# The state part's unit halves move from two PSUM banks to four, and the sample's small products are placed between half tiles

## The chip, the cores and the metric

The kernel runs on all eight cores of one Trainium2 chip, as the same program with other data. The metric is the device time in microseconds of the slowest core. In the profile PE is TensorE, DVE VectorE, ACT ScalarE, POOL GpSimd and SP SyncE; L1924 is line 1924 of the kernel before. One core holds 128 partitions of SBUF, and eight PSUM banks, numbered 0 to 7, into which PE writes.

## The reference, cut to what matters

One layer of a hybrid encoder, over a prompt of 2048 rows and a sample of 64 rows, D = 1024. A projection of the normed rows gives the operands of a window attention and of a state-space scan; both results are gated, projected and summed. The part that the change touches is the scan (`ssd_scan`), which for a chunk of rows computes

```python
w = jnp.einsum('bcign,bcjgn->bcijg', cm, bm)[..., None] * decay
y = jnp.einsum('bcijgh,bcjghp->bcighp', w, xdt)                      # inside the chunk
states = jnp.einsum('bcjgn,bcjghp->bcghpn', bm, xdt * decay_end[..., None])
h = h * d[..., None, None] + s                                       # from chunk to chunk
y = y + jnp.einsum('bcign,bcghpn->bcighp', cm, h_in) * jnp.exp(acs)[..., None]
y = y + d_skip * xs
```

for 16 heads of 64 in two groups g, with a state of 128 per head.

## The kernel before

Each core owns 256 prompt rows and 8 sample rows (264 columns; activations lie with features on the partitions). It rebuilds the state that enters its rows from all earlier rows (four passes, before the stretch of this change), and then works its own rows through the scan in three **units**: unit 0 and unit 1 are 128 prompt rows each, unit 2 (`u == OT`) is the sample, of which it needs only 8 columns.

A **tile** is one 128x1024 block of weights. Each is loaded by SP into one of four slots (SP waits until the tile four places back is done), split by ACT into a high part (`high_w`, L741), by DVE into a low part (`low_w`, L1164), both three tiles ahead, and multiplied on PE by `project`: for each of eight blocks k three matmuls (L1667 to L1669) of 264 columns. The engines work their instructions in the order in which they are written, and wait on semaphores.

The state part doesn't stand by itself. The list `BESIDE_SSD` has 32 tiles, `za` 0 to 7, then `ga` and `oa` in turn, then `gb`; I call them tile 0 to tile 31. Behind some of them each engine has its **steps** of a unit (`SSD_AT`). Unit 0 begins behind tile 3, unit 1 behind tile 9, unit 2 behind tile 15:

- `start`: PE forms B times C and turns B (`ssd_products`, bank 4) and turns the first half of x (`ssd_turn_x`, bank 3). ACT makes decays of half 0 (`ssd_decays`, L950 and L955). DVE weighs x (`ssd_x`, L1404), masks, and makes the decays' sums of half 1 (`ssd_segs`, L1425).
- `turn`: PE turns the second half of x, into bank 3 again (L1887). DVE weighs it. For unit 2 ACT copies both halves of the turned rows into `x_rows` (`x_mine_rows`, L935), then copies b and c (`ssd_rows`, L977 and L978), and releases PE by them.
- `pick` (unit 2 alone): PE picks the core's 8 columns out of x and c with small matmuls into bank 6 (`pick_mine`, L1895 and L1898). ACT copies them (`mine`).
- `mix`: DVE multiplies decays with the masked products; ACT makes `decay_in`.
- `first` and `second`: the two halves (half 0, half 1) of the unit's output. PE: `ssd_inter` (C times the entering state, bank 6, L1924), `ssd_intra` (inside the chunk, bank 5, L1937), and the new state (bank 7, L1946). DVE: `ssd_y`, that is y1 (reads bank 6, L1445), y2 (reads bank 5, L1448) and four additions (L1452); then `ssd_state` (reads bank 7, L1461). POOL decays the state (L711).

Both halves use the same two banks 6 and 5, so PE waits in the second one until DVE has read them for the first one (`s_y1`, `s_y2`), and for bank 7 until DVE has added the state (`s_state`).

Behind tile 7 the attention's gated rows still need their low part (`low_at`, L1384); tile 9, the first `oa` tile, waits for the last of them (`gated_lo`). DVE makes it at tile 8, behind the step `first` of unit 0 and a `low_w`. Unit 0's `second` stands behind tile 8.

Tiles 22 to 28 have the steps of the gated norm (`gate`, `square`, `mean` at L1952, `root`, `scale`, `low`), behind them come the `ob` and the `out` tiles.

Of the kernel before, what the change touches and what calls it, by code (L numbers as in the profile page):

```python
# [24 lines left out]
P = 128  # L25
D = 1024
KT = D // P
# [3 lines left out]
HEAD = 64  # L31
# [10 lines left out]
BANK = 512  # L42
# [188 lines left out]
def build_program():  # L231
# [239 lines left out]


    SCORED, ATTENDED = (3, 1), 7
    SSD_AT = {}
    for u, first in enumerate((3, 9, 15)):
        steps = {"start": 0, "turn": 1, "mix": 2, "first": 4, "second": 5}
        if u == OT:
            steps = {"start": 0, "turn": 1, "pick": 2, "mix": 3, "first": 5, "second": 6}
        for kind, i in steps.items():
            SSD_AT.setdefault(first + i, []).append((kind, u))  # L480
# [14 lines left out]
    with es, nc.Block() as block:  # L495
# [230 lines left out]
        def _(act):  # L726
# [378 lines left out]
            for i, t in enumerate(BESIDE_SSD):  # L1105
                high_w(AT[t] + AHEAD)
                if t[0] == "za":
                    za_gate(t[1])
                    if t[1]:
                        high_at(t[1] - 1)  # L1110
                if t[0] == "ga":
                    if t[1] == 0:
                        high_at(KT - 1)
                    if t[1] >= 2:
                        act.wait_ge(S["dve_emptied"], EVAC_AT[SEG_AT["oa", t[1] - 2, 0]][1])
                    else:
                        act.wait_ge(S["gated"], KT - 1 + t[1])
                    gate(t, z_gate[:, t[1] % 2, :]).then_inc(S["act_emptied"], 1)
                if t[0] == "gb":
                    gate(t, gate_b[:, t[1], :]).then_inc(S["act_emptied"], 1)  # L1120
                for step in SSD_AT.get(i, ()):
                    kind, u = step
                    if kind == "start":
                        ssd_decays(u, 0)
                    if kind == "turn":
                        if u == OT:
                            x_mine_rows(0)
                            x_mine_rows(1)
                        ssd_rows(u)
                        ssd_decays(u, 1)  # L1130
                    if kind == "pick":
                        mine()
                    if kind == "mix":
                        ssd_into(u)
                    if kind == "square":
                        for f in range(KT):
                            y_square(f)
                    if kind == "root":
                        y_roots()
                    if kind == "scale":  # L1140
                        for f in range(KT):
                            y_high(f)
# [7 lines left out]
        def _(dve):  # L1150
# [287 lines left out]
            def ssd_y(u, g):  # L1438
                r, n, _, c = unit(u)
                i = 2 * u + g  # L1440
                x = x_own[:, :, u * P:(u + 1) * P] if u < OT else x_mine
                v = [z[:, 0:BANK].rearrange("p (k n) -> p k n", n=P)[:, :, 0:n] for z in (banks[:, 6, :], banks[:, 5, :])]
                dve.wait_ge(S["s_inter"], i + 1)
                dve.wait_ge(S["s_into"], u + 1)
                dve.tensor_tensor(y_tmp[:, :, 0:n], v[0], decay_in[:, g * 4:(g + 1) * 4, 0:n], ALU.mult).then_inc(S["s_y1"], 1)  # L1445
# [147 lines left out]
            for i, t in enumerate(BESIDE_SSD):  # L1593
# [14 lines left out]
                for step in SSD_AT.get(i, ()):  # L1608
# [11 lines left out]
                        ssd_mix(u)  # L1620
                    if kind in ("first", "second"):
                        g = ("first", "second").index(kind)
                        ssd_y(u, g)
                        ssd_state(u, g)
                    if kind == "gate":
                        for f in range(KT):
                            y_gated(f)
# [19 lines left out]
        def _(pe):  # L1647
# [212 lines left out]
            def ssd_products(u):  # L1860
                r, n, c, _ = unit(u)
                if u:
                    pe.wait_ge(S["s_b_kept"], u)
                    pe.wait_ge(S["s_gb_masked"], u)
                else:
                    pe.wait_ge(S["x_weighed"], len(X_ORDER))
                if u < OT:
                    for g in range(2):
                        pe.matmul(banks[0:r, 4, g * P:g * P + n], b_own[:, g, c:c + r], c_own[:, g, c:c + n],
                                  start=True, stop=True)  # L1870
                else:
                    pe.wait_ge(S["s_y2"], 2 * u)
                    for g in range(2):
                        pe.transpose(banks[0:r, 5, g * P:(g + 1) * P], c_own[:, g, c:c + r], ident)
                for g in range(2):
                    mm = pe.transpose(banks[0:r, 4, (2 + g) * P:(3 + g) * P], b_own[:, g, c:c + r], ident)
                mm.then_inc(S["s_gb"], 1)

            def ssd_turn_x(u, halves):
                r, n, c, _ = unit(u)  # L1880
                for g in halves:
                    if u or g:
                        pe.wait_ge(S["s_xdt"], 2 * u + g)
                    if u == OT and g:
# [2 lines left out]
                        mm = pe.transpose(banks[0:r, 3, k * P:(k + 1) * P], x_own[:, 4 * g + k, c:c + r], ident)  # L1887
                    mm.then_inc(S["s_x_turned"], 1)

            def pick_mine():  # L1890
                pe.wait_ge(S["s_rows"], 2)
                pe.wait_ge(S["s_b_kept"], OT + 1)
                pe.wait_ge(S["s_y1"], 2 * OT)
                for k in range(KT):
                    pe.matmul(banks[:, 6, k * MINE:(k + 1) * MINE], x_rows[0:SAMPLE, k * P:(k + 1) * P], pick,  # L1895
                              start=True, stop=True)
                for g in range(2):
                    mm = pe.matmul(banks[:, 6, (KT + g) * MINE:(KT + g + 1) * MINE], c_rows[0:SAMPLE, g * P:(g + 1) * P], pick,  # L1898
                                   start=True, stop=True)
                mm.then_inc(S["s_picked"], 1)  # L1900
# [9 lines left out]
            def ssd_inter(u, g):  # L1910
# [7 lines left out]
                    pe.wait_ge(S["s_state"], 2 * u - 2 + g + 1)  # L1918
                else:
                    pe.wait_ge(M["state_s_in"], 16)  # L1920
                if i:
                    pe.wait_ge(S["s_y1"], i)
                for k in range(4):
                    mm = pe.matmul(banks[:, 6, k * P:k * P + n], st[:, (4 * g + k) * P:(4 * g + k + 1) * P], queries,  # L1924
                                   start=True, stop=True)
                mm.then_inc(S["s_inter"], 1)

            def ssd_intra(u, g):
                r, n, c, _ = unit(u)
                i = 2 * u + g  # L1930
                pe.wait_ge(S["s_mix_ready"], i + 1)
                if i:
                    pe.wait_ge(S["s_y2"], i)
                for h in range(8):
                    o = slice(h % 2 * HEAD, (h % 2 + 1) * HEAD)
                    f = (8 * g + h) * HEAD
                    mm = pe.matmul(banks[o, 5, h // 2 * P:h // 2 * P + n], xdt[0:r, f:f + HEAD], mix[0:r, 8 * g + h, 0:n],  # L1937
                                   start=True, stop=True)
                mm.then_inc(S["s_intra"], 1)
                pe.wait_ge(S["s_xde"], i + 1)  # L1940
# [72 lines left out]
            for i, t in enumerate(BESIDE_SSD):  # L2013
                if t == ("oa", 0, 0):
                    pe.wait_ge(S["gated_lo"], KT)
                project(t, (at_hi, at_lo) if t[0] == "oa" else None)

                if i == 0:
                    turn(X_ORDER[-2])
# [6 lines left out]
                for step in SSD_AT.get(i, ()):  # L2026
# [4 lines left out]
                    if kind == "turn":  # L2031
                        ssd_turn_x(u, [1])
                    if kind == "pick":
                        pick_mine()
                    if kind == "mix" and u == OT:
                        mine_products()
                    if kind == "first":
                        ssd_inter(u, 0)
                        ssd_intra(u, 0)
                    if kind == "second":  # L2040
                        ssd_inter(u, 1)
                        ssd_intra(u, 1)
                    if kind == "mean":
                        for f in range(KT):
                            y_mean(f)
# [116 lines left out]
```

## Time and profile before

| what | value |
|---|---|
| three runs, us | 661.44, 663.48, 664.70; median 663.48 |
| the profiled execution, us | 661.01; span of its slowest core (core 0) 659.1 |
| spans of the eight cores, us | 659.1, 657.1, 657.9, 651.0, 658.3, 650.5, 654.8, 647.5 |
| PE busy in core 0 | 609.4 us, 92% of the span |
| DVE, ACT, POOL busy | 438.7, 355.0, 75.4 us |

The span runs from a core's first to its last instruction; the profiled execution's time lies 1.9 us above the slowest span. Eight cores do the same work and differ by up to 11.6 us, so a change has to be followed on the cores that are slow, not on core 0 alone. A busy share says little here, for a matmul that runs at the lower clock counts as busy too.

### The profile page before, as it was taken

Reading aid. Unit: us, or ns where it says so; the run is one execution under the profiler, and the core shown is the slowest. Engines: PE = TensorE matmul, PEld = TensorE weight load, DVE = VectorE, ACT = ScalarE, POOL = GpSimd, SP = SyncE. Lnnn points to the kernel's source line nnn. Section 1 sums busy time; section 2 is a strip of 40 time slices with the busy share of each in tenths; the row PEclk is TensorE's granted clock in tenths of the full one; section 3 lists DMA queues with packets and bytes.
Section 4 is the critical chain, followed back from the end, with each engine's and each line's share of the span. In section 5 each row is a group of like instructions: output and inputs, shape, how many; then the busy total and the mean of one; then the engine's idle time right before and its main releaser. Section 6 shows DMA issues by size and latency. Waiting matters only on the chain.

```text
span 659.1 us, 13144 instructions; the slowest of 8 cores (647.5 to 659.1 us)
## 1 busy us (share of the span) xinstructions
PE 609.4 (92%) x4508; PEld 583.2 (88%) x4508; DVE 438.7 (67%) x777; ACT 355.0 (54%) x643; POOL 75.4 (11%) x115
## 2 busy tenths in 40 slices
PE   6999988799999998798899999999997989998797
PEld 5898988689999997798799999899996989998797
DVE  3879888406655577669567885866798773555654
ACT  4568768625665463657265654585483543264431
POOL 0120034401031015000020002000021110000000
PEclk8999999899999999989899999999998998899799
DMA  8654561112322245212152134633341333349453
GB/s 223 190 164 139 173 219 65 66 40 98 121 96 96 97 118 172 99 65 96 33 173 85 65 96 120 174 103 105 124 151 65 129 112 113 106 129 268 140 166 125
DMA packets 30944, 81.07 MB, mean 123 GB/s; under 512 B 3232, under 2 KB 13344, under 8 KB 30880
## 3 DMA queue, kind: packets, MB, share of 16 engines
q1 hardware_dynamic: 27248, 67.60, 32.7%
q0 software_dynamic: 3632, 12.64, 6.5%
q8 instruction: 37, 0.61, 0.4%
q14 instruction: 27, 0.22, 0.1%
HBM read 77.23 MB, written 2.73 MB: 121 GB/s over the span
## 4 chain that ended last, share of the span: by engine, by line
PE 61%; DVE 16%; issue 8%; ACT 8%; DMA 6%; DVEq 1%; ACTq 0%; POOL 0%; SPq 0%; POOLq 0%
PE banks L1667 16%; PE banks L1668 15%; PE banks L1669 15%; DMA w_lo_f<-w_tiles 5%; DVE w_lo L1164 3%; DVE shared L1337 3%; PE banks L1856 3%; PE banks L1843 2%; DVE hp_f L1201 2%; ACT w_hi L741 1%; PE banks L1799 1%; PE banks L1800 1%; ACT shared L803 1%; DMA ho_hi_f<-x_t 1%; DVE shared L1252 1%
## 5 line engine op out<-in xcount | busy, mean ns | idle before, releaser
L1667 PE MATMUL banks<-hp,w_hi 128*128 128x258 f32 (+2 forms) x544 | 168.5, 310 | 4.3 <-DVE w_lo L1164 4.3
L1668 PE MATMUL banks<-hp,w_hi 128*128 128x258 f32 (+2 forms) x544 | 164.9, 303 | 0.0
L1337 DVE SCALAR_TENSOR_TENSOR shared<-shared,params_sb 128x385 f32<-128x385 f32 (+3 forms) x126 | 96.0, 762 | 103.4 <-POOL shared L575 53.7
L1669 PE MATMUL banks<-hp,w_lo 128*128 128x258 f32 (+2 forms) x544 | 164.8, 303 | 0.0
L741 ACT ACTIVATE w_hi<-w_lo_f 128x1024 fp32r<-128x1024 f32 x110 | 115.5, 1050 | 83.5 <-DMA w_lo_f<-w_tiles 83.4
L1164 DVE TENSOR_TENSOR w_lo<-w_lo_f,w_hi 128x1024 fp32r<-128x1024 f32 x103 | 126.9, 1233 | 49.7 <-ACT w_hi L741 48.6
L1667 PE MATMUL banks<-ho_hi,w_hi 128*128 128x264 f32 (+3 forms) x432 | 133.1, 308 | 6.1 <-ACT at_hi_f L912 3.5
L1668 PE MATMUL banks<-ho_lo,w_hi 128*128 128x264 f32 (+3 forms) x432 | 128.3, 297 | 0.0
L1669 PE MATMUL banks<-ho_hi,w_lo 128*128 128x264 f32 (+3 forms) x432 | 128.2, 297 | 0.0
L1667 PEld LDWEIGHTS banks<-hp,w_hi 128*128 128x128 f32 x544 | 104.7, 192 | 5.0 <-issue 4.6
L1668 PEld LDWEIGHTS banks<-hp,w_hi 128*128 128x128 f32 x544 | 104.5, 192 | 0.1
L1669 PEld LDWEIGHTS banks<-hp,w_lo 128*128 128x128 f32 x544 | 104.2, 192 | 0.0
L1667 PEld LDWEIGHTS banks<-ho_hi,w_hi 128*128 128x128 f32 x432 | 83.5, 193 | 9.7 <-issue 9.0
L1668 PEld LDWEIGHTS banks<-ho_lo,w_hi 128*128 128x128 f32 x432 | 83.6, 194 | 0.9 <-issue 0.5
L1669 PEld LDWEIGHTS banks<-ho_hi,w_lo 128*128 128x128 f32 x432 | 83.4, 193 | 0.0
L838 ACT ACTIVATE shared<-banks 128x258 f32<-128x258 f32 (+3 forms) x72 | 30.1, 420 | 77.9 <-PE banks L1669 77.8
L1667 PE MATMUL banks<-at_hi,w_hi 128*128 128x264 f32 x128 | 38.8, 303 | 2.2 <-DVE shared L1502 1.6
L852 ACT ACTIVATE shared<-shared,params_sb 128x385 f32<-128x385 f32 (+3 forms) x42 | 34.6, 823 | 8.4 <-ACT shared L838 7.2
L1668 PE MATMUL banks<-at_lo,w_hi 128*128 128x264 f32 x128 | 37.8, 295 | 0.0
L1669 PE MATMUL banks<-at_hi,w_lo 128*128 128x264 f32 x128 | 37.6, 294 | 0.0
L864 ACT ACTIVATE shared<-shared 128x512 f32<-128x512 f32 (+1 forms) x40 | 22.9, 572 | 19.4 <-DVE shared L1337 19.2
L1856 PE MATMUL banks<-shared 128*128 128x128 f32 x224 | 30.7, 277 | 0.0
(245 smaller groups left out, 892.6 us busy)
## 6 DMA issues: line engine op xcount, KB each, us to landing
w_lo_f<-w_tiles SPq DMA_DIRECT2D x110, 512.0 KB, 3.6
row_tile<-x_rows POOLq DMA_DIRECT2D x10, 512.0 KB, 3.8
hp_f<-x_t SPq DMA_DIRECT2D x2, 1032.0 KB, 12.6
hp_f<-x_t POOLq DMA_DIRECT2D x2, 1032.0 KB, 9.4
hp_f<-acs_dram POOLq DMA_DIRECT2D x2, 1024.0 KB, 11.1
hp_f<-x_t SPq DMA_DIRECT2D x2, 776.0 KB, 6.1
hp_f<-x_t POOLq DMA_DIRECT2D x2, 776.0 KB, 7.5
shared<-x_t SPq DMA_DIRECT2D x1, 1056.0 KB, 13.2
```

What stands on the lines that cost most here:

```text
L741: act.activation(w_hi[:, i % SLOTS, :, :], w_raw[:, i % SLOTS, :, :], ACT.Copy).then_inc(S["w_hi_ready"], 1)
L838: act.activation(pre[:, slot, at:at + n], bank_of(s)[:, 0:n], ACT.Copy).then_inc(S["act_emptied"], 1)
L852: act.activation(acc[:, i % 3, H0:at], pre[:, slot, H0:at], ACT.Identity, bias=conv_wb[:, c, TAPS:TAPS + 1], scale=conv_wb[:, c, H0:TAPS]) ...
L864: last = act.activation(acc[:, i % 3, LEAD:PASS_COLS[p]], acc[:, i % 3, LEAD:PASS_COLS[p]], ACT.Silu)
L1164: dve.tensor_tensor(w_lo[:, i % SLOTS, :, :], w_raw[:, i % SLOTS, :, :], w_hi[:, i % SLOTS, :, :].bitcast(FP32), ALU.subtract).then_inc(S[ ...
L1201: last = dve.scalar_tensor_tensor(h[:, k, :], x[:, k, :], params[:, A_NORM + k:A_NORM + k + 1], mean_place(b)[1], ALU.mult, ALU.mult)
L1337: ins = dve.scalar_tensor_tensor(acc[:, i % 3, H0:n], pre[:, slot, j:n - H0 + j], conv_wb[:, c, j:j + 1], acc[:, i % 3, H0:n], ALU.mult, A ...
L1667: pe.matmul(out, w_hi[:, w, k, :], hi[:, k, :], start=k == 0, stop=False)
L1668: pe.matmul(out, w_hi[:, w, k, :], lo[:, k, :], start=False, stop=False)
L1669: mm = pe.matmul(out, w_lo[:, w, k, :], hi[:, k, :], start=False, stop=k == KT - 1)
L1843: mm = pe.transpose(banks[:, 3, m * P:(m + 1) * P], acc[:, slot, LEAD + m * P:LEAD + (m + 1) * P], ident)
L1856: mm = pe.matmul(banks[:, 5 + i % 2, 0:P], b_tok[:, p % 2, m, g * P:(g + 1) * P], xw[:, i % 2, m, :], start=m == 0, stop=m == PASS_TILES[p ...
```

## The change

1. Half 0 keeps banks 6 and 5; half 1 uses banks 3 and 4, which `ssd_turn_x` and `ssd_products` have left by then. Half 1's waits on `s_y1` and `s_y2` of half 0 go; in their place come waits on `s_xdt` (bank 3 read) and `s_b_kept` (bank 4 read). The next unit's `start` waits for `s_y2` and `s_y1` of this unit's half 1.
2. DVE adds the state before it forms y.
3. For unit 2, ACT copies `x_rows` half 0 in the step `start`, ahead of its decays, instead of in `turn`.
4. For unit 2, `pick_mine` is cut in two (five blocks of x, then three blocks of x and c's two), and its second part, and both halves' `ssd_intra` with the state product, run in the middle of tiles 18, 21 and 22, between blocks 3 and 4 of `project`.

```diff
+    INTER, INTRA = (6, 3), (5, 4)
     SSD_AT = {}
+    HALFWAY = {15 + 3: ("pick", OT), 15 + 6: ("first", OT), 15 + 7: ("second", OT)}
...
                     if kind == "start":
+                        if u == OT:
+                            x_mine_rows(0)
                         ssd_decays(u, 0)
                     if kind == "turn":
                         if u == OT:
-                            x_mine_rows(0)
                             x_mine_rows(1)
                         ssd_rows(u)
                         ssd_decays(u, 1)
...
                         g = ("first", "second").index(kind)
+                        ssd_state(u, g)
                         ssd_y(u, g)
-                        ssd_state(u, g)
...
                 if u:
                     pe.wait_ge(S["s_b_kept"], u)
                     pe.wait_ge(S["s_gb_masked"], u)
+                    pe.wait_ge(S["s_y2"], 2 * u)
...
                 for g in halves:
+                    if u and not g:
+                        pe.wait_ge(S["s_y1"], 2 * u)
...
-            def pick_mine():
+            def pick_mine(part):
                 pe.wait_ge(S["s_rows"], 2)
                 pe.wait_ge(S["s_b_kept"], OT + 1)
-                pe.wait_ge(S["s_y1"], 2 * OT)
-                for k in range(KT):
+                pe.wait_ge(S["s_y1"], 2 * OT - 1)
+                for k in (range(5), range(5, KT))[part]:
                     pe.matmul(banks[:, 6, k * MINE:(k + 1) * MINE], x_rows[0:SAMPLE, k * P:(k + 1) * P], pick,
                               start=True, stop=True)
+                if not part:
+                    return
...
-                if i:
-                    pe.wait_ge(S["s_y1"], i)
+                if g:
+                    pe.wait_ge(S["s_xdt"], i + 1)
+                elif u:
+                    pe.wait_ge(S["s_y1"], i - 1)
                 for k in range(4):
-                    mm = pe.matmul(banks[:, 6, k * P:k * P + n], st[:, (4 * g + k) * P:(4 * g + k + 1) * P], queries,
+                    mm = pe.matmul(banks[:, INTER[g], k * P:k * P + n], st[:, (4 * g + k) * P:(4 * g + k + 1) * P], queries,
                                    start=True, stop=True)
...
-                if i:
-                    pe.wait_ge(S["s_y2"], i)
+                if g:
+                    pe.wait_ge(S["s_b_kept"], u + 1)
+                elif u:
+                    pe.wait_ge(S["s_y2"], i - 1)
...
+                if i in HALFWAY:
+                    project(t, source, ks=range(KT // 2))
+                    kind, u = HALFWAY[i]
+                    if kind == "pick":
+                        pick_mine(1)
+                    else:
+                        ssd_intra(u, ("first", "second").index(kind))
+                    project(t, source, ks=range(KT // 2, KT))
+                else:
+                    project(t, source)
...
                     if kind == "pick":
-                        pick_mine()
+                        pick_mine(0)
...
                     if kind == "first":
                         ssd_inter(u, 0)
-                        ssd_intra(u, 0)
+                        if u < OT:
+                            ssd_intra(u, 0)
```

`second` changes like `first`. `ssd_intra` still holds the state product of bank 7 with its waits (`s_xde`, `s_b_kept`, `s_state`).

## Rows read from the trace of the kernel before

**Rows 1.** The cores: span and mean granted clock of three of them.

```profile
core 0: 659.1 us, clock 0.972
core 2: 657.9 us, clock 0.979
core 4: 658.3 us, clock 0.977
```

**Rows 2.** Timeline of PE, core 0: start, us, what, count; idle before, releaser.

```profile
497.35 1.13 PE L1924 MATMUL banks<-shared,state 128*128 128x128 f32 x8 [2.23 <-DVE shared L1445]
501.19 1.10 PE L1946 MATMUL banks<-shared,hp_f 128*128 128x512 f32 x2 [1.68 <-DVE state L1461]
502.87 0.36 PE L1667 MATMUL banks<-at_hi,w_hi 128*128 128x264 f32 x1 [0.59 <-DVE at_lo L1384]
503.07 0.28 PE L1668 MATMUL banks<-at_lo,w_hi 128*128 128x264 f32 x1
...
538.04 0.60 PE L1887 MATMUL banks<-consts_sb,shared 128*64 128x128 f32 x4 [1.79 <-ACT hp_f L935]
...
541.47 1.95 PE L1895 MATMUL banks<-consts_sb,hp_f 64*128 64x8 f32 x16
```

**Rows 3.** Stretches of core 0, tiles 12, 9, 18, 21: length, PE busy, clock, DMA.

```profile
514.75:517.80 3.05, 3.05 (x28) 1.00 0.54 165
502.87:507.55 4.68, 4.68 (x26) 0.64 0.02 4
543.79:548.52 4.73, 4.73 (x26) 0.64 0.14 55
557.18:561.89 4.71, 4.71 (x28) 0.64 0.16 64
```

**Rows 4.** Timeline of DVE, core 0, units 0 and 1.

```profile
496.52 0.68 DVE L1445 TENSOR_TENSOR shared<-banks,shared 128x512 f32<-128x512 f32 x1
...
498.18 1.93 DVE L1452 SCALAR_TENSOR_TENSOR hp_f<-shared,params_sb 128x128 f32<-128x128 f32 x4
500.35 0.69 DVE L1461 TENSOR_TENSOR state<-state,banks 128x512 f32<-128x512 f32 x1 [0.24 <-DVE hp_f L1452]
...
502.09 0.43 DVE L1384 TENSOR_TENSOR at_lo<-at_lo_f,at_hi 128x264 fp32r<-128x264 f32 x1
...
526.25 1.14 DVE L1452 SCALAR_TENSOR_TENSOR hp_f<-shared,params_sb 128x128 f32<-128x128 f32 x4
```

**Rows 5.** Timeline of POOL, core 0.

```profile
498.63 1.07 POOL L711 TENSOR_TENSOR state<-state,tables 128x512 f32<-128x512 f32 x1 [6.68 <-PE banks L1924]
```

**Rows 6.** Stretches of core 4: length, PE busy, clock, DMA.

```profile
498.00:512.00 14.00, 9.51 (x78) 1.00 0.13 39
536.00:552.00 16.00, 14.13 (x118) 1.00 0.30 100
552.00:572.00 20.00, 20.00 (x151) 0.83 0.33 107
```

**Rows 7.** Timeline of DVE, core 0, unit 2's start and turn.

```profile
535.15 0.68 DVE L1404 TENSOR_TENSOR shared<-banks,tables 64x512 f32<-64x512 f32 x1 [0.31 <-DVE hp_f L1392]
...
537.69 1.21 DVE L1164 TENSOR_TENSOR w_lo<-w_lo_f,w_hi 128x1024 fp32r<-128x1024 f32 x1
538.88 0.68 DVE L1404 TENSOR_TENSOR shared<-banks,tables 64x512 f32<-64x512 f32 x1
```

**Rows 8.** Timeline of ACT, core 0, unit 2's start and turn.

```profile
531.27 1.62 ACT L950 ACTIVATE shared<-hp_f,tables 64x8 f32<-64x8 f32 x8
532.99 0.26 ACT L955 ACTIVATE shared<-shared 64x64 f32<-64x64 f32 x1
536.09 1.06 ACT L741 ACTIVATE w_hi<-w_lo_f 128x1024 fp32r<-128x1024 f32 x1 [2.84 <-DMA w_lo_f<-w_tiles]
...
537.32 0.58 ACT L935 ACTIVATE hp_f<-banks 64x512 f32<-64x512 f32 x1
539.66 0.59 ACT L935 ACTIVATE hp_f<-banks 64x512 f32<-64x512 f32 x1 [1.76 <-DVE shared L1404]
...
540.42 0.37 ACT L978 ACTIVATE hp_f<-banks 64x256 f32<-64x256 f32 x1
```

More of the change, by code:

```diff
@@ L1441, in ssd_y @@
                 x = x_own[:, :, u * P:(u + 1) * P] if u < OT else x_mine
-                v = [z[:, 0:BANK].rearrange("p (k n) -> p k n", n=P)[:, :, 0:n] for z in (banks[:, 6, :], banks[:, 5, :])]
+                v = [banks[:, b, 0:BANK].rearrange("p (k n) -> p k n", n=P)[:, :, 0:n] for b in (INTER[g], INTRA[g])]
                 dve.wait_ge(S["s_inter"], i + 1)
@@ L1871, in ssd_products @@
                 else:
-                    pe.wait_ge(S["s_y2"], 2 * u)
                     for g in range(2):
@@ L1936, in ssd_intra @@
                     f = (8 * g + h) * HEAD
-                    mm = pe.matmul(banks[o, 5, h // 2 * P:h // 2 * P + n], xdt[0:r, f:f + HEAD], mix[0:r, 8 * g + h, 0:n],
+                    mm = pe.matmul(banks[o, INTRA[g], h // 2 * P:h // 2 * P + n], xdt[0:r, f:f + HEAD], mix[0:r, 8 * g + h, 0:n],
                                    start=True, stop=True)
@@ L2015, in _ @@
                     pe.wait_ge(S["gated_lo"], KT)
-                project(t, (at_hi, at_lo) if t[0] == "oa" else None)
+                source = (at_hi, at_lo) if t[0] == "oa" else None
+                if i in HALFWAY:
[8 more added lines that the diff above has]
+                    project(t, source)
                 if i == 0:
@@ L2038, in _ @@
                         ssd_inter(u, 0)
-                        ssd_intra(u, 0)
+                        if u < OT:
+                            ssd_intra(u, 0)
                     if kind == "second":
                         ssd_inter(u, 1)
-                        ssd_intra(u, 1)
+                        if u < OT:
+                            ssd_intra(u, 1)
                     if kind == "mean":
```

## The prediction, made before the changed kernel was run

> **What bounds the kernel now.** I read the spans of the cores first, then PE's timeline through the 32 tiles, then clocks by stretch, then DVE and ACT around each wait of PE. The spans [rows 1] tell that three cores end within 1.2 us of each other, so the result is set by whichever of them the change helps least. In the stretch of the state part PE is what ends last: it waits in only a few places, and those are in units 0 and 2. In unit 0's second half it stands 2.23 us for y1, 1.68 us for the state's addition and 0.59 us for the last low part of the attention [rows 2]; in unit 2 it stands 1.79 us for ACT's copy of the turned rows. The second kind of loss is the clock. A tile takes 3.05 us at a granted clock of 1.00, and 4.68, 4.73, 4.71 us where the mean is 0.64 [rows 3], that is, where a part of it runs at 1.2 and the rest at 2.4 GHz; tile 22 reads as tile 21. Each costs 1.63 to 1.68 us. Ahead of tile 9 PE had stood for the 4.50 us above, with products between; ahead of tile 18 it ran 2.4 us of products of 8 columns (541.47 to 543.79); ahead of tiles 21 and 22 again products of 8 columns. Core 4 differs: its clock is 1.00 around the first two places, and 0.83 over the 20 us of tiles 21 and 22 [rows 6], which is 6.8 us at half clock, the same two drops as in core 0. So the drops at first and second of unit 2 are common, and those at tiles 9 and 18 core 0 pays and core 4 doesn't.
>
> **Unit 0, the four banks.** The waits for y1 and y2 go. PE leaves tile 8 at 495.1 (497.35 less the 2.23 us) and does inter and intra by 497.2 (they took 2.16 us, 497.35 to 501.19 less the wait of 1.68 us). The state product then needs bank 7. DVE turns to this step at 496.52, now adds the state first (0.69 us [rows 4]), and is done at 497.2: no wait worth naming. The product takes 1.10 us, so PE is through at 498.3, where before it was at 502.3. But tile 9 waits for the attention's low part, and this stands on DVE behind the same work as before: state, y1, y2, four additions, a weights' low part. That chain runs without a gap from 496.52 to 502.52 [rows 4], and turning its order round doesn't shorten it. So the 4.0 us gained ahead of tile 9 are stood out in front of tile 9. What I allow is one thing: the four additions took 1.93 us where the same four take 1.14 in unit 1 [rows 4], and over them lies POOL's decay of the second half, 498.63 to 499.70 [rows 5]. That decay waits for PE's second inter, which now ends 2.2 us earlier, so it falls on DVE's reads of PSUM instead. Bounds: 0 and 0.79 us; I take 0.8, as the two rows differ in nothing else that the trace shows. PE's stand becomes one piece of 3.7 us, 498.3 to 502.1, instead of three with products between. The longest single stand so far, 2.23 us, was followed by full clock, and the three together by a low stretch in core 0 and by none in core 4 [rows 2, 3, 6]. I expect a drop on every core: no change in core 0, in core 4 between 0 and 1.65 us more, of which I take 1.5, since a piece of it may fall into the stand.
>
> **Units 0 to 2, the new waits at start.** `s_y2` and `s_y1` of the unit before: y2 comes later by the 0.69 us of the state's addition ahead of it [rows 4], and no row of before has PE wait at either start. I take 0, and 0.5 us at most.
>
> **Unit 2, the copy that moves forward.** In the step start ACT now stands until DVE has weighed the first half (535.15 plus 0.68 is 535.83 [rows 7]). Before, it did the decays in that time, at 531.27 [rows 8]. The copy takes 0.58 us and is done at 536.5, so PE turns the second half at 536.65 in place of 538.04: the 1.79 us wait shrinks by 1.4. What is queued behind the waiting copy on ACT: the decays of half 0, 531.27 to 533.25 before, 2.0 us, now 536.45 to 538.4; then the weights' high part for tile 19, which started at 536.09 when its load had landed and starts now at 538.4, ending 539.5. Who waits for that: DVE's low part of the same tile (1.21 us, to 540.7), and behind it, in order, the weighing of the second half (0.68 us, to 541.4), for which ACT's second copy waits, and then the copies of c and b; those took 1.13 us from 539.66 to 540.79 [rows 8], so 542.65. `pick_mine` waits for all of it: it starts at 542.8. PE, freed early, has done tile 17 (3.1 us from 537.0) by 540.15. So 1.4 us are gained and a wait of 2.65 us appears; pick starts at 542.80, before at 541.47: 1.33 us lost. Bounds: 0.9 (tile 19's load itself later, so that less is added) to 1.8.
>
> **Pick in two parts.** The products are the same 2.4 us, in two pieces of 1.2. The stand of 2.65 us and the first piece make 3.9 us in which PE does almost nothing, more than the 2.4 us that went before the slow tile 18. So I expect the clock to drop on every core: at most 1.68 us, at least 0; I take 1.1, as the drop overlaps the second piece, which the clock hardly slows. Core 0 loses its old drop here (1.68), core 4 had none.
>
> **First and second of unit 2.** The products of 8 columns are now cut by a half tile of 1.5 us dense work. No stretch of sparse work is then longer than about 1 us, where before some 1.5 us came together with a state product. I take both drops as gone on all cores: minus 1.66 and 1.65, together 3.31 us; the other bound is 0. Hidden behind PE stay DVE's y (it reads a half tile later, and the next user of it is the gate behind tile 22) and POOL's decay.
>
> **The cuts themselves.** A tile's first matmul behind small products takes 0.20 us to the next one instead of 0.12 (502.87 to 503.07 [rows 2]). Three cuts with two edges each: 0.5 us; bounds 0.2 and 1.0.
>
> **The sum.** Core 0: -0.8 + 0 + (1.33 + 1.1 - 1.68) - 3.31 + 0.5 = -2.9, so 656.2. Core 4: -0.8 + 1.5 + (1.33 + 1.1) - 3.31 + 0.5 = +0.3, so 658.6. Core 2 starts at 657.9 and with core 4's sum would stay below it; the others start lower. The slowest span goes from 659.1 to 658.6: -0.5 us. Against the profiled execution's 661.01 that is 660.5. That execution is faster than the median of the three runs, 663.48; with the same 0.5 us off I forecast 663.0. Own range: all terms of core 4 at their low ends (-2.9, where core 0 and core 2 end near 657) to their high ends (+3.0): 661 to 666.
>
> **Rivals.** (A) Faster: the wait at pick doesn't form, because ACT's copy or the weights' split isn't as bound as the rows of one execution make it. For it: the moved copy removes a wait that is plain in the rows. Against: ACT works strictly in the written order, and the links of the chain are all long rows. Then core 4 has -0.8 + 1.5 - 1.4 - 3.31 + 0.5 = -3.5, core 0 -6.7, slowest 654.8, so 4.3 less: 659.2. (B) Slower: the cuts don't keep the clock up but break it more often, each of the split tiles 18, 21 and 22 and the one behind them having a low stretch at the full price. Beyond the forecast that is 0.55 + 3.31 + 1.65 = 5.5 us: 668.5. It decides from three such stretches on; two bring 666.3. For it: products of 8 columns were followed by a drop each time in tiles 21 and 22. Against: half a tile at full rate now lies between any two groups. The Trainium skill, page "TensorE: Matmul & The Clock Gate", section on a second failure mode by cycling of PSUM queues, says that a kernel which goes round PSUM banks in short groups lets the engine idle in between so often that its clock swings to and fro; by that rule this change ends at (B)'s 668.5. The trace bears it out only where products are small: unit 1 has the same turns with 128 columns, and tile 12 ahead of them and its neighbours run at 3.05 us. (C) The four banks bring all of unit 0's 4.5 us, because tile 9's wait goes as well. Against it stands DVE's chain without a gap; then 659 or less.
>
> **How the numbers follow.** Half a per cent, 3.3 us, is about what a measurement of this kernel can tell from no change. The forecast has 0.5, with (A) 0.25, (C) 0.05 and (B) 0.15; 0.05 is left for what I don't see. Within 0.5% (660.2 to 666.8) lies most of the forecast, a little of (A) and of (B): 0.54. Faster 0.28, slower 0.18. The range takes in (A) and most of (B): 657.8 to 668.
>
> **What would show it.** Right: no wait on L1924's and L1946's in unit 0, and some 3.7 us of PE ahead of tile 9 with the low part (L1384) as releaser; less than 0.6 us ahead of unit 2's second turn, and 2 to 3 us ahead of the first pick product with ACT as releaser; ACT's high part for tile 19 some 2.3 us later; tiles 21 and 22 together at 3.1 us each plus their products, at clock 1.00. Wrong: no wait at pick, or clocks well below 1.00 in the half tiles.

## The result, and the profile after

The changed kernel takes 668.74 us (median of 15 runs) against 663.75 of the kernel before, run beside it: a ratio of 1.0069 with a 95% interval of 1.0043 to 1.0095. It is slower by 0.4 to 1.0%, where 663.0 was forecast and 668.0 was the upper end. Disturbed runs are in the medians and left out of every ratio here.

First the cores of the changed kernel, which answer to [rows 1].

```profile
core 0: 662.5 us, clock 0.969
core 2: 669.0 us, clock 0.969
core 4: 663.9 us, clock 0.967
```

All three are longer and their clock is lower. Since a core's span also holds other stages, I look at the **stage** of the change alone: from the first product of unit 0 to the first mean of the gated norm. Over the eight cores it lasts 97.39 us on average before and 101.50 us after, so the stage is 4.11 us longer in these two executions, about the size of the whole loss (0.69% of 663.75 is 4.6). The time that TensorE ran at 1.2 GHz in the stage, summed from the trace's record of the granted clock, is 9.8 us on average before (3.4 to 13.7 by core) and 16.2 after (13.7 or more on every core).

PE's timeline in core 0 after (start, us, what, count; idle before, releaser) answers to [rows 2].

```profile
500.75 1.10 PE L1957 MATMUL banks<-shared,hp_f 128*128 128x512 f32 x2 [0.29 <-DVE state L1464]
505.77 0.56 PE L1670 MATMUL banks<-at_hi,w_hi 128*128 128x264 f32 x1 [3.92 <-DVE at_lo L1387]
...
540.29 0.60 PE L1892 MATMUL banks<-consts_sb,shared 128*64 128x128 f32 x4 [0.58 <-ACT hp_f L937]
...
546.37 1.25 PE L1900 MATMUL banks<-consts_sb,hp_f 64*128 64x8 f32 x10 [2.58 <-ACT hp_f L980]
...
547.90 0.28 PE L1672 MATMUL banks<-ho_hi,w_lo 128*128 128x264 f32 x1
...
548.19 0.42 PE L1671 MATMUL banks<-ho_lo,w_hi 128*128 128x264 f32 x1
...
550.09 1.45 PE L1900 MATMUL banks<-consts_sb,hp_f 64*128 64x8 f32 x6
551.39 1.00 PE L1905 MATMUL banks<-consts_sb,hp_f 64*128 64x8 f32 x4
...
557.93 0.42 PE L1670 MATMUL banks<-at_hi,w_hi 128*128 128x264 f32 x1
...
558.49 0.28 PE L1670 MATMUL banks<-at_hi,w_hi 128*128 128x264 f32 x1
```

The two waits of 2.23 and 1.68 us are gone, and one of 3.92 us for the attention's low part stands ahead of tile 9. The 1.79 us ahead of the turn are 0.58, and 2.58 us stand ahead of pick. A matmul of 264 columns takes 0.28 us at 2.4 GHz and 0.42 at 1.2, so the rows show where the clock fell: in the first half of tile 18, some 1.7 us after pick had begun, and it stayed down until 558.2, in tile 19.

The stretches of core 0 after (length, PE busy, granted clock, DMA share, GB/s) answer to [rows 3]: tile 9, the two halves of tile 18, tile 19, the two halves of tile 21, and the whole stage.

```profile
505.77:511.06 5.29, 5.29 (x26) 0.55 0.01 3
547.55:550.16 2.61, 2.61 (x14) 0.60 0.01 3
552.32:555.33 3.01, 3.01 (x14) 0.50 0.00 0
555.78:560.11 4.33, 4.33 (x27) 0.71 0.33 121
563.66:565.35 1.69, 1.69 (x16) 1.00 0.66 160
566.90:568.63 1.73, 1.73 (x16) 1.00 0.00 0
478.74:580.50 101.76, 93.47 (x726) 0.92 0.34 109
```

Tiles 21 and 22 run at 1.00 now, as forecast. Tile 18 and most of tile 19 don't, and tile 9 is 0.61 us longer than its 4.68. In core 4, where before only tiles 21 and 22 were slow [rows 6], the stretches of tile 9 with unit 1's first products, of pick with tiles 18 and 19, and of tiles 21 and 22 read:

```profile
511.50:518.00 6.50, 6.34 (x32) 0.56 0.01 3
553.00:567.00 14.00, 14.00 (x76) 0.63 0.16 47
569.50:581.00 11.50, 11.50 (x104) 1.00 0.31 100
```

ACT's timeline in core 0 after answers to [rows 8].

```profile
539.56 0.59 ACT L937 ACTIVATE hp_f<-banks 64x512 f32<-64x512 f32 x1 [4.68 <-DVE shared L1407]
540.05 1.63 ACT L952 ACTIVATE shared<-hp_f,tables 64x8 f32<-64x8 f32 x8
541.93 1.04 ACT L743 ACTIVATE w_hi<-w_lo_f 128x1024 fp32r<-128x1024 f32 x1
...
544.99 0.59 ACT L937 ACTIVATE hp_f<-banks 64x512 f32<-64x512 f32 x1 [1.75 <-DVE shared L1407]
...
545.75 0.37 ACT L980 ACTIVATE hp_f<-banks 64x256 f32<-64x256 f32 x1
```

ACT stands 4.68 us at the copy that moved forward, then does the decays, then the high part for tile 19, which starts 5.72 us behind unit 2's first turned block (541.93 less 536.21) where before it was 3.34 (536.09 less 532.75). The second copy waits for DVE's weighing, and pick for the copy at 545.75: the chain that was forecast.

DVE's timeline in core 0 after, unit 0's step `first` and the two low parts behind it, answers to [rows 4].

```profile
499.93 0.68 DVE L1464 TENSOR_TENSOR state<-state,banks 128x512 f32<-128x512 f32 x1
...
502.18 1.14 DVE L1455 SCALAR_TENSOR_TENSOR hp_f<-shared,params_sb 128x128 f32<-128x128 f32 x4
503.85 1.22 DVE L1167 TENSOR_TENSOR w_lo<-w_lo_f,w_hi 128x1024 fp32r<-128x1024 f32 x1 [0.52 <-DVE hp_f L1455]
504.99 0.43 DVE L1387 TENSOR_TENSOR at_lo<-at_lo_f,at_hi 128x264 fp32r<-128x264 f32 x1
```

The four additions fell from 1.93 to 1.14 us, but 0.52 us of idle time lie behind them, where before it was 0.24. From the start of the state's addition to the start of the low part it is 5.06 us; before it was 5.57 from the start of y1 to the low part.

The stage cut at the same instructions in each kernel, from their starts on PE's timeline, in us:

| from | to | core 0 before, after | core 4 before, after |
|---|---|---|---|
| unit 0's first product | unit 1's | 32.20, 32.16 | 30.49, 33.35 |
| unit 1's first product | its second product with the state | 19.02, 19.02 | 19.02, 19.07 |
| there | first pick product | 15.06, 16.46 | 15.09, 16.85 |
| first pick product | unit 2's first product with the state | 13.22, 16.48 | 11.68, 16.46 |
| there | first mean of the norm | 20.33, 17.65 | 19.94, 17.02 |
| sum | | 99.82, 101.76 | 96.22, 102.75 |

The last row of stretches is the gain that was forecast. It is more than eaten by the row above it. On the mean of the eight cores the five rows change by +1.0, 0.0, +1.2, +3.8 and -1.9 us.

### The profile page after: what moved, and what is told of

Same layout as the page of the kernel before. It is cut to its first block, busy times and chain, and to the rows that moved or that the text cites. A ratio compares the mean times of both kernels' runs of the same rounds, so it can differ in the third digit from the quotient of the medians.

```text
span 669.0 us, 13156 instructions; the slowest of 8 cores (656.8 to 669.0 us)
## 1 busy us (share of the span) xinstructions
PE 611.6 (91%) x4508; PEld 583.8 (87%) x4508; DVE 440.8 (66%) x777; ACT 354.6 (53%) x643; POOL 75.5 (11%) x115
## 4 chain that ended last, share of the span: by engine, by line
PE 58%; DVE 17%; issue 9%; ACT 8%; DMA 6%; DVEq 1%; POOL 0%; ACTq 0%; SPq 0%; POOLq 0%
PE banks L1670 15%; PE banks L1671 15%; PE banks L1672 15%; DMA w_lo_f<-w_tiles 5%; DVE w_lo L1167 3%; PE banks L1859 3%; DVE shared L1340 2%; ACT w_hi L743 2%; PE banks L1846 2%; DVE hp_f L1204 2%; PE banks L1802 1%; PE banks L1803 1%; DMA ho_hi_f<-x_t 1%; ACT shared L805 1%; DVE shared L1255 1%
## 5 line engine op out<-in xcount | busy, mean ns | idle before, releaser
L1670 PEld LDWEIGHTS banks<-at_hi,w_hi 128*128 128x128 f32 x128 | 25.7, 201 | 6.8 <-issue 6.8
```

Source lines behind the costliest of these rows:

```text
L1670: pe.matmul(out, w_hi[:, w, k, :], hi[:, k, :], start=k == 0, stop=False)
```

## The experiments

Three explanations stood against each other. Mine: the new stands ahead of tile 9 and of pick cost mainly by the clock that falls with them, and pick's second piece keeps it down. Theory W: the waits cost their own length, and the clock is a bystander. Theory C, rival (B) of the prediction: the cuts themselves break the clock. All results in one table; the ratio is to runs of the kernel before on the same chip, stage and time at 1.2 GHz are means over the eight cores of one profiled execution.

| kernel | ratio, 95% interval | stage, us | at 1.2 GHz, us |
|---|---|---|---|
| before | 1 | 97.39 | 9.8 |
| after | 1.0069, 1.0043 to 1.0095 | 101.50 | 16.2 |
| e1_copy_behind | 0.9994, 0.9963 to 1.0026 | 96.40 | 8.1 |
| e2_pick_whole | 1.0053, 1.0009 to 1.0097 | 99.12 | 11.1 |
| e3_halves_only | 0.9973, 0.9933 to 1.0013 | 95.02 | 5.1 |
| e4_filled | 0.9934, 0.9906 to 0.9963 | 95.28 | 0.0 |
| e5_banks_only | 1.0013, 0.9971 to 1.0055 | 96.87 | 9.8 |
| e6_cuts_only | 0.9955, 0.9923 to 0.9986 | 94.64 | 2.6 |
| e7_low_early | 0.9987, 0.9945 to 1.0030 | 93.51 | 1.7 |
| e8_filled_behind | 0.9926, 0.9894 to 0.9958 | 93.48 | 0.0 |
| e9_fill_pick | one run, 662.83 us (before 666.74) | 96.82 | 6.0 |
| e10_fill_tile9 | one run, 666.92 us (before 666.74) | 99.66 | 10.2 |
| e11_combined | 0.9911, 0.9879 to 0.9942 | 92.73 | 0.0 |

**e1_copy_behind**: the changed kernel, with ACT's moved copy behind the decays instead of ahead of them.

```diff
                     if kind == "start":
-                        if u == OT:
-                            x_mine_rows(0)
                         ssd_decays(u, 0)
+                        if u == OT:
+                            x_mine_rows(0)
```

> One edit to the changed kernel: in unit 2's start ACT copies the turned rows behind its decays instead of ahead of them. Three theories stand. T (the clock): the change loses by two stands of PE that lower the clock on every core, 3.9 us ahead of tile 9 and 2.58 us plus small products at pick, and the second piece of pick inside the slow tile 18 keeps it low for 10.2 us. C (the cuts): what costs is the cutting of tiles by small products itself. W (the waits): what costs is the length of the waits alone. T expects: the wait ahead of the first pick product falls from 2.58 us to under 1.0, ACT's weights copy for tile 19 is back by about 2 us, the low stretch there falls from 10.2 us to at most 3.4 to 6.8, and the time is at 0.995 to 1.003 of the kernel before (the changed kernel: 1.007). W expects 1.003 to 1.005 (2 us of wait less, the low stretch as long as it was). C expects 1.005 to 1.008, as all three cuts are still there.

PE's waits ahead of the turn and of pick, core 0:

```profile
536.61 0.60 PE L1892 MATMUL banks<-consts_sb,shared 128*64 128x128 f32 x4 [0.72 <-ACT hp_f L937]
...
540.94 1.25 PE L1900 MATMUL banks<-consts_sb,hp_f 64*128 64x8 f32 x10 [0.84 <-ACT hp_f L980]
```

The decays no longer stand behind the copy, and pick waits 0.84 us instead of 2.58. On six cores tile 18 then runs at full clock; on core 1 the clock still fell for 10.2 us there and on core 6 for 6.8, with waits of 0.83 and 0.81 us. The place of one copy is thus worth the whole loss (1.0069 against 0.9994), but a wait's length alone doesn't tell on which core the clock falls.

**e2_pick_whole**: the changed kernel, with pick in one piece behind tile 17.

```diff
-                for k in (range(5), range(5, KT))[part]:
+                for k in range(KT):
...
-                if not part:
-                    return
...
-    HALFWAY = {15 + 3: ("pick", OT), 15 + 6: ...
+    HALFWAY = {15 + 6: ...
```

> One edit to the changed kernel: pick stands in one piece behind tile 17 again, tile 18 isn't cut; the moved copy and its 2.6 us wait stay. T expects the wait unchanged at about 2.6 us, but the low stretch after it 3.4 to 6.8 us in place of 10.2, so 1 to 2.5 us less than the changed kernel: 1.003 to 1.006 of the kernel before. W expects no difference to the changed kernel (1.006 to 1.008). C expects a third of the loss gone, at most 1.005, with the low stretch no shorter than the wait explains.

The stretches of pick and of tile 18 in core 0:

```profile
552.29:555.82 3.53, 3.52 (x20) 0.62 0.19 73
555.86:560.40 4.54, 4.54 (x23) 0.55 0.00 0
```

The wait of 2.56 us is still there, and the clock still falls on every core, but for 6.8 us on six cores and 3.4 on two, where after it is 10.2 on five, 13.7 on one and 6.8 on two. The stage is 2.4 us shorter than that of the changed kernel, of which 1.9 lie between the first pick product and unit 2's first product with the state (16.27 and 14.35 us, means of the cores). So the second piece of pick between two slow half tiles does keep the clock down, as the trace shows; the ratios of the two kernels (1.0053 and 1.0069) are too near each other to show it in the time.

**e3_halves_only**: the kernel before, with the products inside the chunk and the state product of unit 2 in the middle of tiles 21 and 22, nothing else.

```diff
+    HALFWAY = {15 + 6: ("first", OT), 15 + 7: ("second", OT)}
...
-                project(t, (at_hi, at_lo) if t[0] == "oa" else None)
+                source = (at_hi, at_lo) if t[0] == "oa" else None
+                if i in HALFWAY:
+                    project(t, source, ks=range(KT // 2))
+                    kind, u = HALFWAY[i]
+                    ssd_intra(u, ("first", "second").index(kind))
+                    project(t, source, ks=range(KT // 2, KT))
+                else:
+                    project(t, source)
...
-                        ssd_intra(u, 0)
+                        if u < OT:
+                            ssd_intra(u, 0)
...
```

> The kernel before with one part of the change alone: unit 2's products inside the chunk and its state products in the middle of tiles 21 and 22; two banks, the copy in turn and pick in one piece as before. T expects tiles 21 and 22 at clock 1.00 on all cores and nothing else changed: 1.5 to 3.3 us less, 0.994 to 0.998 of the kernel before. C expects 1.000 or more. W expects 1.000, as no wait changes.

No core has a low stretch at tiles 21 and 22; before, cores 0 to 4 had two there and core 5 one. The stage gains 2.37 us; the interval of the time just reaches 1. Theory C is wrong for these two cuts.

**e4_filled**: the changed kernel, with matmuls in the two stands, 30 ahead of tile 9 and 18 ahead of pick, into banks that are free there. Nobody reads their results, and nothing of the computation is left out.

```diff
+            def keep_clock(t, n, ready, count):
+                pe.wait_ge(*low_made(AT[t]))
+                pe.wait_ge(S[ready], count)
+                at = 6 if ready == "s_y1" else 7
+                _, c, cols = PIECES[t][0]
+                for k in range(n):
+                    pe.matmul(banks[:, at, 0:cols], w_hi[:, AT[t] % SLOTS, k % KT, :], ho_hi[:, k % KT, HALO:HALO + cols],
+                              start=True, stop=True)
...
                 if t == ("oa", 0, 0):
+                    keep_clock(t, 30, "s_y1", 1)
                     pe.wait_ge(S["gated_lo"], KT)
...
                     if kind == "pick":
+                        keep_clock(BESIDE_SSD[i + 1], 18, "s_state", 2 * OT)
                         pick_mine(0)
```

> The changed kernel with idle time filled: ahead of tile 9 PE does 30 matmuls of 264 columns (3.6 us) into bank 6, whose result nobody reads, and ahead of the first pick product 18 (2.3 us) into bank 7, each shorter than the wait that stands there. Every wait keeps its releaser and its end; only PE isn't idle in it. T expects the clock at 1.00 through tile 9 and the low stretch at pick gone or at 3.4 us, the stage of the 22 tiles 4 to 7 us shorter than in the changed kernel, and a time of 0.995 to 0.999 of the kernel before. W and C expect no difference to the changed kernel (1.006 to 1.009).

PE's timeline in core 0: the last added matmuls and tile 9, then the added ones and pick's two pieces.

```profile
508.75 1.49 PE L1967 MATMUL banks<-ho_hi,w_hi 128*128 128x264 f32 x11
510.54 0.36 PE L1670 MATMUL banks<-at_hi,w_hi 128*128 128x264 f32 x1 [0.30 <-DVE at_lo L1387]
...
546.80 2.34 PE L1967 MATMUL banks<-ho_hi,w_hi 128*128 128x264 f32 x18
549.54 1.25 PE L1900 MATMUL banks<-consts_sb,hp_f 64*128 64x8 f32 x10 [0.40 <-ACT hp_f L980]
...
552.36 0.83 PE L1900 MATMUL banks<-consts_sb,hp_f 64*128 64x8 f32 x6
553.05 0.59 PE L1905 MATMUL banks<-consts_sb,hp_f 64*128 64x8 f32 x4
```

And the two halves of tile 18 and tile 19:

```profile
550.72:552.40 1.68, 1.68 (x14) 1.00 0.02 5
553.57:555.30 1.73, 1.73 (x14) 1.00 0.05 9
555.57:558.70 3.13, 3.13 (x28) 1.00 0.53 160
```

The chains that PE waits for are no shorter than in the changed kernel: pick starts 16.99 us after unit 1's second product with the state (16.46 in the changed kernel). What is gone is every low stretch of the stage, on all cores, and with them 6.2 us of stage. From the first pick product to unit 2's first product with the state it is 11.94 us, against 16.48 in core 0 of the changed kernel. Theory W would have the time unchanged; the ratio fell from 1.0069 to 0.9934. This is the experiment that settles the cause: with the waits still there and the clock kept up, the loss is gone.

The Trainium skill, page "TensorE: Matmul & The Clock Gate", section "What's actually happening", describes the lower clock as the resting state, from which activity releases the engine; e4 agrees, since matmuls without any use kept it at 1.00.

**e5_banks_only**: the kernel before with parts 1 and 2 of the change (four banks, state before y).

```diff
+    INTER, INTRA = (6, 3), (5, 4)
...
-                        ssd_y(u, g)
                         ssd_state(u, g)
+                        ssd_y(u, g)
```

> The kernel before with two parts of the change alone: four banks with their waits, and the state added ahead of y on DVE. The copy in turn, pick in one piece, no tile cut. T (the clock) expects one stand of 3.9 us ahead of tile 9 in place of three pieces of 4.5 us together, and behind it the clock low for 3.4 to 6.8 us on every core, where before it fell on four of eight; unit 2 as before. Stage of the 22 tiles 97 to 99.5 us as a mean of the cores (before 97.4), time 0.999 to 1.005 of the kernel before. If the four banks did bring what they take away in waits (W), the stage would be 4 us shorter and the time 0.994.

All cores stand 3.92 us ahead of tile 9 and have 3.4 or 6.8 us at 1.2 GHz there; before, cores 1, 2, 4 and 5 had none. Time and stage don't move: what the banks save is paid back at tile 9.

**e6_cuts_only**: the kernel before with part 4 of the change (all three cuts), without the banks and the moved copy.

```diff
+    HALFWAY = {15 + 3: ("pick", OT), 15 + 6: ("first", OT), 15 + 7: ("second", OT)}
...
+                    if kind == "pick":
+                        pick_mine(1)
+                    else:
+                        ssd_intra(u, ("first", "second").index(kind))
```

> The kernel before with the cuts alone: pick in two parts, both of unit 2's products inside the chunk with their state products in the middle of tiles 18, 21, 22. Two banks, the copy in turn, y ahead of the state. T expects that without the longer stands the cuts keep the clock up: the low time in the stage at most 5 us as a mean of the cores (before 9.8), the stage 94 to 95.5 us (before 97.4), time 0.993 to 0.998. C (the cuts cost) expects a stage no shorter than the 95.0 of the run with two cuts, a low stretch at tile 18 on most cores, and a time of 0.998 to 1.003.

The same half tiles, tile 18's two and tile 19, core 0:

```profile
548.18:549.91 1.73, 1.73 (x14) 1.00 0.80 287
551.03:552.77 1.74, 1.74 (x14) 1.00 0.00 0
553.03:556.10 3.07, 3.07 (x27) 1.00 0.54 153
```

With no stand ahead of pick, pick in two pieces leaves the clock at 1.00 through tiles 18 and 19 on all eight cores. Pick in one piece, with 0.31 us of wait at most ahead of it, doesn't always: four cores of the kernel before and seven in e5 have 3.4 us at 1.2 GHz at tile 18. The cuts alone make the kernel faster (0.9955), and theory C falls for all three of them.

**e7_low_early**: e1, and DVE makes the attention's last low part ahead of unit 0's first state addition, and a weights' low part behind unit 0's second.

```diff
-                low_w(AT[t] + AHEAD)
+                if i != 8:
+                    low_w(AT[t] + AHEAD)
...
-                if t == ("ga", 0, 0):
-                    low_at(KT - 1)
...
+                        if i == 7:
+                            low_at(KT - 1)
                         ssd_state(u, g)
                         ssd_y(u, g)
+                        if i == 8:
+                            low_w(AT[t] + AHEAD)
```

> The changed kernel with the copy behind the decays, and with unit 0's tile 9 freed: DVE makes the last low part of the attention ahead of unit 0's first state addition, and the low part of tile 11's weights behind unit 0's second half instead of ahead. T and the account of DVE's chain expect the 3.9 us ahead of tile 9 gone and a shorter stand of 1 to 2.5 us at unit 1's start, where PE now waits for y2 before it writes bank 4; the clock at 1.00 around tiles 9 and 10 on most cores; stage 91.5 to 94.5 us (with the copy alone behind: 96.4), time 0.990 to 0.997. If the chain isn't what bounds tile 9, the stand stays within 0.5 us and the time is that of the run with the copy behind, 0.999.

The 3.92 us ahead of tile 9 are gone, and smaller waits come in their place, core 0:

```profile
500.33 1.10 PE L1960 MATMUL banks<-shared,hp_f 128*128 128x512 f32 x2 [1.48 <-DVE state L1464]
...
505.44 0.68 PE L1876 MATMUL banks<-shared 128*128 128x128 f32 x4 [1.11 <-DVE shared L1451]
...
510.55 0.63 PE L1895 MATMUL banks<-consts_sb,shared 128*128 128x128 f32 x4 [0.87 <-DVE shared L1407]
```

With products between them, these three leave the clock at 1.00 on all cores. Only cores 2 and 6 have a low stretch in the stage, 6.8 us at pick. The stage is 2.9 us shorter than e1's; the time (0.9987, where 0.990 to 0.997 was expected) doesn't show it, with an interval of nearly a per cent. That difference stays open.

**e8_filled_behind**: e1 with 30 unread matmuls ahead of tile 9 and 5 ahead of pick.

```diff
+                    keep_clock(t, 30, "s_y1", 1)
...
+                        keep_clock(BESIDE_SSD[i + 1], 5, "s_state", 2 * OT)
```

> The changed kernel with the copy behind the decays and the idle time filled as in the filled run: 30 matmuls nobody reads ahead of tile 9, 5 ahead of pick. All waits as in the run with the copy behind. T expects no low clock in the stage on any core, 93 to 94.5 us of stage (filled alone 95.3, copy behind alone 96.4), time 0.988 to 0.994. W expects the time of the run with the copy behind, 0.997 to 1.002.

No low stretch on any core; five matmuls do ahead of pick where the wait is short.

**e9_fill_pick** and **e10_fill_tile9**: the changed kernel with only the 18 ahead of pick, and with only the 30 ahead of tile 9.

```diff
+                        keep_clock(BESIDE_SSD[i + 1], 18, "s_state", 2 * OT)
```

That is e9; e10 has this line instead:

```diff
+                    keep_clock(t, 30, "s_y1", 1)
```

> The changed kernel with the idle time ahead of pick alone filled (18 matmuls), the stand ahead of tile 9 left as it is. T expects tile 9 as in the changed kernel (3.9 us wait, low for 3.4 to 6.8 us) and no low stretch at pick and tiles 18 and 19: stage 96.5 to 98.5 us as a mean of the cores (changed kernel 101.5, both filled 95.3). This gives the price of the low stretch at pick by itself: 3 to 5 us.

> The changed kernel with the stand ahead of tile 9 alone filled (30 matmuls), pick left as it is. T expects tile 9 at 3.1 us and clock 1.00, and the low stretch of 6.8 to 10.2 us at pick as in the changed kernel: stage 98.5 to 100 us. This gives the price of the low stretch at tile 9 by itself: 1.5 to 3 us. With the other run the two prices should add up to the 6.2 us that both together gave.

They price the two places, by one execution each: where only tile 9's low stretch is left (e9) the stage is 4.7 us shorter than after, where only pick's is left (e10) 1.8 us. Together that is 6.5, and e4 has 6.2. In the stretches themselves, as means of the cores, it takes 16.27 us after and 11.94 in e9 from the first pick product to unit 2's first product with the state, and 32.34 after and 30.06 in e10 from unit 0's first product to unit 1's: 4.3 and 2.3 us.

**e11_combined**: e7 with the 5 matmuls ahead of pick.

```diff
+                        keep_clock(BESIDE_SSD[i + 1], 5, "s_state", 2 * OT)
```

> The run with tile 9 freed (stage 93.5 us, two cores with a low stretch at pick), with 5 matmuls nobody reads in the 0.83 us ahead of pick. T expects no low clock in the stage on any core, a stage of 92 to 93 us on all of them, and a time of 0.988 to 0.995 of the kernel before, below both kernels. If the clock at pick hangs on something else than the idle time, two or so cores keep their low stretch and the stage stays 93.5.

```profile
547.33 0.76 PE L1970 MATMUL banks<-ho_hi,w_hi 128*128 128x264 f32 x5
548.29 1.25 PE L1903 MATMUL banks<-consts_sb,hp_f 64*128 64x8 f32 x10 [0.20 <-ACT hp_f L980]
```

The stage is 92.73 us, the shortest of all, and lies between 92.3 and 93.4 on every core. This version beats both kernels: 0.9911 of before. Against e8 it isn't shown to be faster (the intervals overlap).

## Why the prediction was wrong

**Unit 0, the four banks.** Right in the mechanism: the waits for y1 and y2 vanish, and one stand of 3.92 us (3.7 forecast) with the low part as releaser takes their place. The gain of 0.8 us was 0.29: PE's stands went from 4.50 to 4.21 (0.29 and 3.92). The additions did shrink by the 0.79 us, but the idle time behind them grew from 0.24 to 0.52 us, so that DVE's chain is 0.51 us shorter, and PE's stands show 0.29 of it. What DVE waits for there the trace doesn't name. (The chain was called one without a gap; the 0.24 us stand in rows 4.)

**The clock at tile 9.** Forecast as 0 in core 0 and 1.5 us in core 4. Core 0's tile 9 is 0.61 us longer, and its time at 1.2 GHz there went from 3.4 to 6.8 us, which is what seven of the eight cores have. In core 4, unit 0 to unit 1 took 2.86 us more, where the gain and the clock together made +0.7; some 0.9 of that lies ahead of the stand (from unit 0's first product to its first one with the state core 4 needs 14.68 us, before 13.75) and isn't of this term. What the low clock costs here in the changed kernel is 2.3 us, as a mean of the cores (e10).

**The waits at start.** 0 forecast, 0.5 us at most. At unit 1's start there is none, and the unit takes 19.02 us before and after in core 0. At unit 2's start PE waits for y2 on two of the eight cores, 0.57 us on core 1 and 0.49 on core 3.

**The copy that moves forward.** Right: 0.58 us ahead of the turn (below 0.6), 2.58 ahead of pick (2.65), ACT's high part behind the decays. Net loss 1.40 us in core 0 against 1.33.

**Pick in two parts: the step that failed.** It said that the drop of the clock would cost "at most 1.68 us", the price of one slow tile, and took 1.1 "as the drop overlaps the second piece, which the clock hardly slows". From the first pick product to unit 2's first product with the state the changed kernel needs 16.48 us in core 0, and 11.94 at a clock of 1.00 (e4): the clock costs 4.5 us there, and 4.3 on the mean of the cores (16.27 against 11.94). Two things were overlooked. The clock fell in the first half of tile 18 and stayed down through the second piece and into tile 19, 10.2 us in all: the same two pieces leave the clock alone where nothing has lowered it (e6), and behind the stand they keep it low for longer than pick in one piece does (e2). And the second piece is not insensitive: its ten matmuls take 2.30 us at 1.2 GHz (550.09 to 552.39) and 1.28 at 2.4 (552.36 to 553.64 in e4). The price of a fall had been read off places where dense work followed at once.

**First and second of unit 2.** Right in cores 0 and 4: clock 1.00, and 2.68 and 2.92 us off, where 3.31 less two cuts' share of 0.5 was forecast. Wrong in calling the drops common on the strength of two cores: core 5 had one and cores 6 and 7 none, so they had less to gain, and the mean of the eight is 1.9 us.

**The cuts themselves.** 0.5 us forecast. At 1.00, pick to unit 2's first product takes 11.68 us uncut (before, core 4) and 11.94 cut (e4): 0.26 us for one of three cuts, within the bounds.

**The sum.** Core 0 was to gain 2.9 us and lost 1.94. Of the 4.8 us between, some 3.7 are pick's clock (+3.26 where -0.58 and a cut's 0.17 stood), 0.8 the stretch of unit 0, the rest small. Core 4 was to lose 0.3 and lost 6.5. The range was added up wrongly, too. With every term of core 4 at the high end that its own paragraph gives (0, 1.65, 0.5, 1.8, 1.68, 0 and 1.0) the sum is +6.6 and not +3.0: unit 2's first and second had 0 as their other bound, and the +3.0 leaves that out. Those bounds would have taken in the measured loss, though not by its terms: core 4 gained 2.9 us where that end has 0, and lost 4.8 us from pick to unit 2's first product with the state where it has 1.68 and a cut.

**The rivals.** (A) fell at once, since the wait at pick formed. (C) fell with the 3.92 us that stand ahead of tile 9. (B)'s 668.5 is nearly what was measured, and at one of its three places, tile 18 and the one behind, the clock did swing as it said; its reason was not the cause. The half tiles 21 and 22 stayed at 1.00, and with all three cuts and no stand ahead of pick (e6) the kernel gained. The same holds for the rule named beside it, from the Trainium skill, page "TensorE: Matmul & The Clock Gate", section "A second HAM failure mode: psum-queue depth-cycling": rounds of short groups in several banks did not lower the clock here, for e11 has the four banks and all three cuts and no low stretch in the stage on any core. What lowered it in the changed kernel is the stands, and at pick the sparse products behind one.

## What to carry to other kernels

A wait that moves and keeps its length is not neutral: look at what PE does right behind it, and price the fall of the clock through all the work up to where it rose again (10.2 us here), not as one slow tile. Where an early copy is put ahead of other work on a strictly ordered engine, follow that work to its last reader before counting the wait it removes. Where a stand can't be removed, a few unread matmuls in it cost little and kept the clock: 6.2 us of stage here, for 48 matmuls.

## What the runs showed of the hardware that was not expected

PE can read as fully busy at the lower clock without any slack in the profile: in e2, pick took 3.53 us with PE busy for 3.52 of them at a clock of 0.62. So a busy share doesn't tell at which clock the work ran, nor whether the clock will hold.

Equal waits don't give equal clocks. In e1 pick waits 0.81 to 0.84 us on every core, and the clock fell on two of eight. In the kernel before, the waits ahead of tile 9 were the same in cores 0 and 4 to within 0.01 us, and tile 9 was slow in core 0 and not in core 4. So one core's trace doesn't price such a place; the mean over eight did, in one execution of each kernel, to within 0.3 us (4.7 and 1.8 against 6.2).
